# Reordering a two-part transformer block at four seams: the start, the first FFN, the gated mixer, the third FFN

## The chip, the cores and the metric

The kernel runs on one core of one Trainium2 chip. The metric is the device time of one execution in microseconds (us). The time before is the median of three runs, 1559.37 us (1559.15 to 1560.65).

## The reference, cut to what matters

A first block of two layers works on 256 tokens of width 1024, and a second block of two layers follows it. Each layer of the first block has an FFN, a mixer (a gated linear recurrence in layer 0, latent attention in layer 1), a second FFN and a gated embedding. The change touches these parts:

```python
def first_block(x, ...):
    for li in range(DEPTH):
        g = norm_gains[li]
        x = x + 0.5 * _swiglu(_rmsnorm(x, g[0]), ffn_w_in[li, 0], ffn_w_out[li, 0])
        h = _rmsnorm(x, g[1])
        x = x + (_hgrn2_mixer(h, ...) if li < N_A_LAYERS else _mla_mixer(h, ...))
        x = x + 0.5 * _swiglu(_rmsnorm(x, g[2]), ffn_w_in[li, 1], ffn_w_out[li, 1])
        gate = jax.nn.sigmoid(_rmsnorm(x, g[3]) @ ple_w_gate[li])
        x = x + gate * (p[li] @ ple_w_in[li])
        if li == N_A_LAYERS - 1:
            shared = _mla_shared_kv(x, positions, kv_norm_in, kv_w_down, ...)
```

The mixer of layer 0 takes its forget gate as `log(lb + (1 - lb) * sigmoid(f))` with lower bounds `lb` from a softmax, and sums these logarithms along the tokens. The second block starts from `mod = silu(c) @ w_ada + b_ada`, which depends on no token and is computed beside the FFNs.

## The kernel before

Activations lie transposed, features on the 128 partitions and 256 tokens along the row, as eight tiles of 128x256. Every float32 matmul with weights is done as three matmuls of split operands (`three`, L1081 to L1083): input low part by weight high part, input high by weight low, and high by high. So weights and inputs are split into a high part (`w_hi`, `xh`) and a low part (`w_lo`, `xl`).

Weights come in chunks of 1 MB, nearly all in two halves of 512 KB. For each half SP issues a DMA into `w_raw` (two buffers, NRAW = 2), ACT writes `w_hi` (`hi`, L700), and DVE writes `w_lo` (`lo`, L1774). `w_hi` and `w_lo` have four slots (NSLOT = 4), so `hi` of chunk c waits until PE has finished chunk c - 4, and SP may load chunk c only once `lo` of chunk c - 2 is done. A chunk is 48 matmuls of 128x256. The order in which each engine does all this is written by hand, one program per engine; they meet at semaphores only.

- **Start.** PE transposes the input `x` (`xtok`, L1242) and then 103 rows of small vectors (`rows0` into `vrow0`, L1246), among them all norm gains. DVE copies both out (L1903, L1908). ACT then makes `xh` = `X` times gain (`high`, L706), DVE `xl` (`low`, L1780). `rows0` is loaded from ACT's queue (L676).
- **FFN** (`ffn`, once per engine). Gate and up halves of a pair of chunks, then 1 / rms (`root` on ACT, L730; `inv` on DVE, L1803), then scale, silu, product, and the split of the hidden tile. The first pair is written out, ten more run in a hardware loop, and eleven chunks of the output matrix follow. Beside it, `modulate` multiplies parts of `w_ada` by `silu(c)` (`csf`) on DVE; POOL loads each part into one of two buffers when the part before the last is done (L543).
- **Small work of the first FFN** (`aside`). Behind the first pair DVE converts positions and constants, copies the other small vectors (L1912 to L1916), and computes `lb` (L1917 to L1927), for which ACT computes an `Exp` (L789). Then ACT makes `csf` (L792).
- **Gated mixer.** Four chunks give the forget gate, four the query. ACT takes eight logarithms (L813) and then splits the chunks ahead. DVE sums the logarithms with eight scans (L1962) and copies `rst` out of PSUM bank 3 (L1964); PE's fourth group of diagonal scores (L1289) needs that bank. Then come seven levels, each one chunk and 32 small matmuls (L1306).
- **Third FFN** (layer 1). Ahead of it lie the two chunks of `kv_w_down` ("kvd"). ACT takes squares of `X` (L896), then splits chunks kvd+3 and kvd+4, then makes `xh` for the FFN.

Of the kernel before, what the change touches and what calls it, by code (L numbers as in the profile page):

```python
# [129 lines left out]
def build(nc, io, known):  # L130
# [283 lines left out]
    def _(sp):  # L414
# [51 lines left out]

        sp.dma_start(xtok[:, :, :], io["x"][0].rearrange("(b p) n -> p b n", p=P)).then_inc(sem["x_landed"], 16)
# [201 lines left out]
    def _(act):  # L669
# [6 lines left out]
        act.dma_start(vrow0[0:103, :], io["rows0"]).then_inc(sem["gains_landed"], 16)  # L676
# [31 lines left out]
        def norm(nu, v, gain, s, free, late=()):  # L708

            if free is not None:  # L710
                act.wait_ge(*when(free))
            else:
                act.wait_ge(*when(("col", 0)))
            for m in range(4):
                high(nu, v, gain, m)
            if free is None:
                hi(1)
# [14 lines left out]
        def ffn(f, nu, v, gain, s, free, late=(), aside=None, before_out=None, summed=False):  # L732

            norm(nu, v, gain, None if summed else s, free, late)
# [15 lines left out]
            def first_pair():  # L750
                hi(c + AHEAD)
                hi(c + NSLOT)
                if s is not None:
                    root(s)
# [40 lines left out]
        ffn(0, 0, 0, g_norm(0, 0), 0, None, range(2, AHEAD), aside, load_late)  # L795


# [99 lines left out]
        hi(first["kvd"] + AHEAD)  # L897
        hi(first["kvd"] + 1 + AHEAD)

# [13 lines left out]
        ffn(2, 6, 4, g_norm(1, 0), 4, ("chunk", first["kvd"] - 1), (), latent_squares, latent_split, True)  # L913
# [149 lines left out]
    def _(pe):  # L1063
# [47 lines left out]
        def as_they_come(b, w, waits, xs=(xh, xl)):  # L1111

            for k in range(KD):
                pe.wait_ge(*when(waits(k)))
# [47 lines left out]
        def ffn(f, nu, s, aside=None, before_out=None):  # L1162
# [5 lines left out]
            def half(c, b, waits, it=None):  # L1168
                pe.wait_ge(lo_ready, 2 * (c + 1) + (0 if it is None else 8 * it))
                w = split(c, (KD, 256))  # L1170
# [65 lines left out]
        pe.wait_ge(sem["ident_landed"], 16)  # L1236
        pe.wait_ge(sem["x_landed"], 16)
# [7 lines left out]
        pe.wait_ge(sem["gains_landed"], 16)  # L1245
        nc.tensor.transpose(bank[4][:, 0:103], vrow0[0:103, :], ident[0:103, 0:103]).then_inc(*did(pe_groups, ("cols", 0)))  # L1246
        release[4] = ("col", 0)
# [515 lines left out]
    def _(dve):  # L1763
# [61 lines left out]
        def ffn(f, nu, v, gain, s, late=(), aside=None, before_out=None, add=None):  # L1825
# [10 lines left out]
            def pair(c, p, it=None):  # L1836
# [4 lines left out]
                if not looped:  # L1841
                    lo(c + AHEAD)
                    lo(c + NSLOT)
                    if s is not None:
                        inv(s)
# [4 lines left out]
                V.tensor_tensor(gate_t[:, p % 2, :, :], two(bank[b][:, :]), rep(rs[:, :], 2), ALU.mult).then_inc(*did(gate_scaled))  # L1850
                if looped:
# [22 lines left out]
            if aside is not None:  # L1874
# [24 lines left out]
        for m in range(4):  # L1899
            if m == 2:  # L1900
                lo(0)
            dve.wait_ge(*when(("xin", m)))
# [575 lines left out]
```

## Time and profile before

| what | value |
|---|---|
| median of three runs | 1559.37 us |
| the profiled execution | 1557.95 us |
| its span | 1556.1 us |
| PE busy | 1491.3 us (96%) |
| PE weight load busy | 1436.0 us (92%) |
| DVE busy | 1095.1 us (70%) |
| ACT busy | 766.3 us (49%) |
| POOL busy | 189.7 us (12%) |
| mean granted clock of TensorE | 0.979 |
| chain that ended last | PE 81%, DVE 12%, ACT 4%, DMA 2% |

The profiled execution is 1.85 us longer than its span, and 1.42 us shorter than the median. Busy shares are of the span; matmul ends are modelled, so idle time of PE is read from its waits. The granted clock is a share of 2.4 GHz; 0.5 would be 1.2 GHz throughout.

### The profile page before, as it was taken

The numbers are of one execution on the slowest core, as the hardware profiler recorded it, in microseconds if no ns is written. First come the engines' busy times: TensorE is split into PE (matmuls) and PEld (weight loads), VectorE is DVE, ScalarE is ACT, GpSimd is POOL, SyncE is SP. The second block draws the span as 40 slices with busy tenths as digits, with TensorE's granted clock in tenths as the row PEclk, the third lists the DMA queues.
The fourth block names the chain that finished last, engine by engine and source line by source line (L and its number), as shares of the span: only waits on it lengthen the run. The fifth ranks groups of instructions, "written<-read, shape, count | busy, mean of one in ns | idle before, by whom it ended". The sixth has DMA issues, their size and how long they took to land.

```text
span 1556.1 us, 31034 instructions
## 1 busy us (share of the span) xinstructions
PE 1491.3 (96%) x12371; PEld 1436.0 (92%) x12371; DVE 1095.1 (70%) x1566; ACT 766.3 (49%) x1149; POOL 189.7 (12%) x227
## 2 busy tenths in 40 slices
PE   6999998999999999999999999999996999989998
PEld 6999998999999998999999899999996996879867
DVE  5886568986896677876677755887568557395683
ACT  5554355465554356444454454544354436354472
POOL 1111013711331010101010001110012000010000
PEclk9999999999999999999999999999997998999999
DMA  7787743345787646766646135776653751066400
GB/s 226 230 271 231 246 147 124 90 128 162 236 271 229 211 136 191 246 219 215 217 129 177 55 122 173 233 251 218 223 160 108 208 149 55 1 181 186 125 1 28
DMA packets 219308, 264.86 MB, mean 170 GB/s; under 512 B 22253, under 2 KB 197325, under 8 KB 219213
## 3 DMA queue, kind: packets, MB, share of 16 engines
q1 hardware_dynamic: 209136, 234.58, 48.5%
q0 software_dynamic: 8960, 27.37, 5.3%
q10 hardware_dynamic: 1117, 1.57, 0.3%
q8 instruction: 68, 1.11, 0.3%
q14 instruction: 27, 0.22, 0.1%
HBM read 262.44 MB, written 1.05 MB: 169 GB/s over the span
## 4 chain that ended last, share of the span: by engine, by line
PE 81%; DVE 12%; ACT 4%; DMA 2%; issue 1%; POOL 0%; SPq 0%; DVEq 0%; ACTq 0%
PE twin L1081 24%; PE twin L1082 24%; PE twin L1083 24%; DVE w_lo L1774 3%; DMA w_raw<-in_ffn_w_in 1%; PE twin L1488 1%; PE twin L1700 1%; ACT w_hi L700 1%; DVE rs L1803 1%; DVE hg_s L1992 1%; PE twin L1502 1%; PE twin L1500 1%; PE twin L1662 1%; DVE hg_f L1974 1%; DVE sq L1973 1%
## 5 line engine op out<-in xcount | busy, mean ns | idle before, releaser
L700 ACT ACTIVATE w_hi<-w_raw 128x1024 fp32r<-128x1024 f32 (+1 forms) x452 | 453.6, 1038 | 459.3 <-PE twin L1083 279.9
L1081 PE MATMUL twin<-xh,w_lo 128*128 128x256 f32 x2312 | 653.5, 283 | 26.2 <-DVE xl L2260 15.0
L1774 DVE TENSOR_TENSOR w_lo<-w_raw,w_hi 128x1024 fp32r<-128x1024 f32 (+1 forms) x452 | 548.1, 1249 | 166.0 <-ACT w_hi L700 165.6
L1082 PE MATMUL twin<-xl,w_hi 128*128 128x256 f32 x2312 | 648.4, 280 | 0.0
L1083 PE MATMUL twin<-xh,w_hi 128*128 128x256 f32 x2312 | 648.2, 280 | 0.0
L1081 PEld LDWEIGHTS twin<-xh,w_lo 128*128 128x128 f32 x2312 | 440.3, 190 | 31.4 <-DVE xl L2260 16.1
L1082 PEld LDWEIGHTS twin<-xl,w_hi 128*128 128x128 f32 x2312 | 439.6, 190 | 1.5 <-issue 1.2
L1083 PEld LDWEIGHTS twin<-xh,w_hi 128*128 128x128 f32 x2312 | 438.1, 189 | 0.2
L1081 PE MATMUL twin<-hh,w_lo 128*128 (+1 forms) x704 | 195.6, 278 | 0.0
L1082 PE MATMUL twin<-hl,w_hi 128*128 (+1 forms) x704 | 195.2, 277 | 0.0
L1083 PE MATMUL twin<-hh,w_hi 128*128 (+1 forms) x704 | 195.2, 277 | 0.0
L543 POOL DMA_DIRECT2D mod_raw<-in_w_ada x128 | 68.9, 542 | 527.4 <-DVE mod_acc L1823 401.2
L1081 PEld LDWEIGHTS twin<-hh,w_lo 128*128 128x128 f32 x704 | 132.9, 189 | 0.0
L1082 PEld LDWEIGHTS twin<-hl,w_hi 128*128 128x128 f32 x704 | 132.2, 188 | 0.0
L1083 PEld LDWEIGHTS twin<-hh,w_hi 128*128 128x128 f32 x704 | 132.1, 188 | 0.0
L1823 DVE SCALAR_TENSOR_TENSOR mod_acc<-mod_raw,csf,mod_acc 128x384 f32<-128x384 f32 x112 | 65.2, 617 | 39.7 <-DMA mod_raw<-in_w_ada 39.4
L622 POOL TENSOR_TENSOR sq<-sq 128x1024 f32<-128x1024 f32 x7 | 16.9, 2408 | 394.3 <-ACT sq L722 394.3
L706 ACT ACTIVATE xh<-X,col 128x256 fp32r<-128x256 f32 x72 | 32.0, 500 | 49.8 <-DVE X L1797 27.8
L665 POOL TENSOR_TENSOR y<-y,rs 128x512 f32<-128x512 f32 x4 | 6.9, 1738 | 343.5 <-DVE rs L1803 343.5
L1850 DVE TENSOR_TENSOR gate_t<-twin,rs 128x512 f32<-128x512 f32 x44 | 30.2, 687 | 26.1 <-PE twin L1083 26.0
L1858 DVE TENSOR_TENSOR up_t<-twin,rs 128x512 f32<-128x512 f32 x44 | 30.2, 686 | 23.6 <-PE twin L1083 23.6
L1081 PE MATMUL twin<-w_hi,xl 128*128 128x256 f32 x160 | 45.5, 285 | 0.0
(363 smaller groups left out, 2077.4 us busy)
## 6 DMA issues: line engine op xcount, KB each, us to landing
w_raw<-in_ffn_w_in SPq DMA_DIRECT2D x176, 512.0 KB, 4.7
w_raw<-in_ffn_w_out SPq DMA_DIRECT2D x88, 512.0 KB, 4.2
w_raw<-in_w_in SPq DMA_DIRECT2D x52, 512.0 KB, 4.7
mod_raw<-in_w_ada POOLq DMA_DIRECT2D x128, 192.0 KB, 4.4
w_raw<-in_a_w_in SPq DMA_DIRECT2D x32, 512.0 KB, 4.2
w_raw<-in_ple_w_gate SPq DMA_DIRECT2D x16, 512.0 KB, 4.2
w_raw<-in_b_w_out SPq DMA_DIRECT2D x16, 512.0 KB, 3.7
w_raw<-in_w_out SPq DMA_DIRECT2D x16, 512.0 KB, 4.5
```

The costliest lines, as they stand in the source:

```text
L543: pool.dma_start(mod_raw[:, n % 2, :], io["w_ada_2"][l][P * k:P * (k + 1), col:col + MOD_COLS]).then_inc(sem[f"mod_landed{n % 2}"], 16)
L622: G.tensor_tensor(sq[:, 0:4, :], sq[:, 0:4, :], sq[:, 4:8, :], ALU.add).then_inc(*did(pool_steps))
L700: A(w_hi[:, c % NSLOT, cols], w_raw[:, c % NRAW, cols], ACT.Copy).then_inc(*did(hi_ready))
L706: A(xh[:, k, :], X[:, k, :], ACT.Copy, scale=gain(k)).then_inc(*did(act_steps, ("xh", nu, k)))
L1081: mm(out, lhs[1], rhs[0], start=start, stop=False, skip_group_check=skip)
L1082: mm(out, lhs[0], rhs[1], start=False, stop=False, skip_group_check=skip)
L1083: return mm(out, lhs[0], rhs[0], start=False, stop=stop, skip_group_check=skip)
L1488: last = nc.tensor.transpose(bank[4 + h][:, dst * P:(dst + 1) * P], p[:, h, src * P:(src + 1) * P], ident)
L1774: V.tensor_tensor(w_lo[:, c % NSLOT, cols], w_raw[:, c % NRAW, cols], f32(w_hi[:, c % NSLOT, cols]), ALU.subtract).then_inc(*did(lo_ready))
L1823: V.scalar_tensor_tensor(acc, raw, cs, acc, ALU.mult, ALU.add).then_inc(sem["mod_steps"], 1)
L1850: V.tensor_tensor(gate_t[:, p % 2, :, :], two(bank[b][:, :]), rep(rs[:, :], 2), ALU.mult).then_inc(*did(gate_scaled))
L1858: V.tensor_tensor(up_t[:, p % 2, :, :], two(bank[b + 1][:, :]), rep(rs[:, :], 2), ALU.mult).then_inc(*did(up_scaled))
```

## The change

1. **Start.** `rows0` is issued by SP ahead of everything, not by ACT. PE transposes it before `x`. DVE copies the gains out first; two of four copies of `X` go to ACT. Both halves of chunk 0 are split between the parts of the input, and PE waits for each half of the chunk on its own.
2. **First FFN.** `root` and `inv` come ahead of the splits of chunk 4. The vector copies of `aside` follow the first gate tile on DVE; the transposes for them come ahead of the sums on PE. The computation of `lb` moves into the FFN's output part (`bounds`).
3. **Gated mixer.** The chunk splits and the logarithms alternate, split first, two logarithms after each; `rst` is copied before the scans.
4. **Third FFN.** Four parts of `xh` and `xl`, chunk kvd+3, four parts, chunk kvd+4.

The diff, cut to its core:

```diff
+        sp.dma_start(vrow0[0:103, :], io["rows0"]).then_inc(sem["gains_landed"], 16)
         sp.dma_start(xtok[:, :, :], io["x"][0].rearrange("(b p) n -> p b n", p=P)).then_inc(sem["x_landed"], 16)
...
-        act.dma_start(vrow0[0:103, :], io["rows0"]).then_inc(sem["gains_landed"], 16)
...
+        def evict(m):
+            act.wait_ge(*when(("xin", m)))
+            A(X[:, 2 * m:2 * m + 2, :], two(bank[m][:, :]), ACT.Copy).then_inc(*did(act_steps, ("x", 0, m)))
+        def norm(nu, v, gain, s, free, late=(), mid=None):
+            act.wait_ge(*when(free))
             for m in range(4):
+                if free == ("col", 0) and m == 1:
+                    evict(1)
+                    hi(0, None, [0])
+                if free == ("col", 0) and m == 2:
+                    evict(3)
+                    hi(0, None, [1])
                 high(nu, v, gain, m)
+                if mid is not None and m == 1:
+                    hi(mid)
...
             def first_pair():
                 hi(c + AHEAD)
-                hi(c + NSLOT)
-                if s is not None:
-                    root(s)
+                if f:
+                    hi(c + NSLOT)
+                root(s)
+                if f == 0:
+                    hi(c + NSLOT)
...
-        hi(0)
         load_others()
         def aside():
-            act.wait_ge(*when("lb_shift"))
-            A(small[:, 16:32], small[:, 0:16], ACT.Exp).then_inc(*did(act_steps, "lb_exp"))
             act.wait_ge(*when(("col", 1)))
             A(csf[:, :], col1[:, 80:88], ACT.Silu).then_inc(*did(act_steps, "csf"))
+        def bounds(q):
+            load_late(q)
+            if q == 3:
+                act.wait_ge(*when("lb_shift"))
+                A(small[:, 16:32], small[:, 0:16], ACT.Exp).then_inc(*did(act_steps, "lb_exp"))
...
-        for h in range(HEADS_A):
-            A(hg_a[:, h, :], hg_a[:, h, :], ACT.Ln, bias=lb[:, h:h + 1], scale=oml[:, h:h + 1]).then_inc(*did(act_steps, ("ln", h)))
         for j in range(4):
             hi(c0 + 4 + j + AHEAD)
+            for h in (2 * j, 2 * j + 1):
+                A(hg_a[:, h, :], hg_a[:, h, :], ACT.Ln, bias=lb[:, h:h + 1], scale=oml[:, h:h + 1]).then_inc(*did(act_steps, ("ln", h)))
...
-        hi(first["kvd"] + AHEAD)
-        hi(first["kvd"] + 1 + AHEAD)
-        ffn(2, 6, 4, g_norm(1, 0), 4, ("chunk", first["kvd"] - 1), (), latent_squares, latent_split, True)
+        ffn(2, 6, 4, g_norm(1, 0), 4, ("chunk", first["kvd"] - 1), [first["kvd"] + 1 + AHEAD], latent_squares, latent_split, True, first["kvd"] + AHEAD)
...
             for k in range(KD):
+                if halves_of is not None and k % 4 == 0:
+                    pe.wait_ge(lo_ready, 2 * halves_of + 1 + k // 4)
                 pe.wait_ge(*when(waits(k)))
...
+            if f == 0:
+                aside()
             if s is not None:
                 sums(s)
-            if aside is not None:
+            if f and aside is not None:
                 aside()
...
                 V.tensor_tensor(gate_t[:, p % 2, :, :], two(bank[b][:, :]), rep(rs[:, :], 2), ALU.mult).then_inc(*did(gate_scaled))
+                if f == 0 and not looped:
+                    aside()
+                    lo(c + NSLOT)
...
+        def first_norm():
+            evict(0)
+            low(0, g_norm(0, 0), 0)
+            evict(2)
+            lo(0, None, [0])
+            low(0, g_norm(0, 0), 1)
+            lo(0, None, [1])
+            low(0, g_norm(0, 0), 2)
+            low(0, g_norm(0, 0), 3)
+            for c in range(1, AHEAD):
+                lo(c)
...
+        dve.wait_ge(*when("rst"))
+        V.tensor_copy(rst[:, :], two(bank[3][:, 0:T])[:, :, 0:1].rearrange("p a n -> p (a n)")).then_inc(*did(dve_steps, "rst_copy"))
         for h in range(HEADS_A):
             dve.wait_ge(*when(("ln", h)))
             V.tensor_tensor_scan(hg_b[:, h, :], const[:, C_RESET:C_RESET + T], hg_a[:, h, :], 0.0, ALU.mult, ALU.add).then_inc(*did(dve_steps, "scans"))
-        dve.wait_ge(*when("rst"))
-        V.tensor_copy(rst[:, :], two(bank[3][:, 0:T])[:, :, 0:1].rearrange("p a n -> p (a n)")).then_inc(*did(dve_steps, "rst_copy"))
...
+        def third_norm():
+            for m in range(4):
+                low(6, g_norm(1, 0), m)
+                if m == 1:
+                    lo(first["kvd"] + AHEAD)
+            lo(first["kvd"] + 1 + AHEAD)
```

What stands in a row on DVE at the start of the program, before:

```order
L1903 COPY X<-twin 128x512 x2
L1774 TENSOR_TENSOR w_lo<-w_raw,w_hi 128x1024 x2
L1903 COPY X<-twin 128x512 x2
L1905 MEMSET small 128x1
L1906 MEMSET small 128x1
L1908 COPY col_62<-twin 128x103
L1780 SCALAR_TENSOR_TENSOR xl<-X,col_62,xh 128x256 x8
L1774 TENSOR_TENSOR w_lo<-w_raw,w_hi 128x1024 x8
```

And with the change (`col_62` holds the gains, `twin` are PSUM banks):

```order
L1918 MEMSET small 128x1
L1919 MEMSET small 128x1
L1921 COPY col_62<-twin 128x103
L1925 COPY X<-twin 128x512
L1796 SCALAR_TENSOR_TENSOR xl<-X,col_62,xh 128x256 x2
L1925 COPY X<-twin 128x512
L1790 TENSOR_TENSOR w_lo<-w_raw,w_hi 128x1024
L1796 SCALAR_TENSOR_TENSOR xl<-X,col_62,xh 128x256 x2
L1790 TENSOR_TENSOR w_lo<-w_raw,w_hi 128x1024
L1796 SCALAR_TENSOR_TENSOR xl<-X,col_62,xh 128x256 x4
L1790 TENSOR_TENSOR w_lo<-w_raw,w_hi 128x1024 x6
```

The gains moved to the head, chunk 0's two halves moved in between the parts of the input, and two copies of `X` left for ACT.

ACT in the gated mixer, from the last sigmoid on, before:

```order
L809 ACTIVATE hg_a<-hg_a 128x512
L813 ACT_TABLE_LOAD
L813 ACTIVATE hg_a<-hg_a,lb,oml 128x256 x8
L700 ACTIVATE w_hi<-w_raw 128x1024 x8
L824 ACT_TABLE_LOAD
```

And with the change:

```order
L822 ACTIVATE hg_a<-hg_a 128x512
L700 ACTIVATE w_hi<-w_raw 128x1024 x2
L828 ACT_TABLE_LOAD
L828 ACTIVATE hg_a<-hg_a,lb,oml 128x256 x2
L700 ACTIVATE w_hi<-w_raw 128x1024 x2
L828 ACTIVATE hg_a<-hg_a,lb,oml 128x256 x2
L700 ACTIVATE w_hi<-w_raw 128x1024 x2
L828 ACTIVATE hg_a<-hg_a,lb,oml 128x256 x2
L700 ACTIVATE w_hi<-w_raw 128x1024 x2
L828 ACTIVATE hg_a<-hg_a,lb,oml 128x256 x2
L837 ACT_TABLE_LOAD
```

The first chunk split moved ahead of all eight logarithms and their table load, which stays a single one.

ACT before the third FFN, before:

```order
L896 ACTIVATE sq<-X 128x512 x4
L700 ACTIVATE w_hi<-w_raw 128x1024 x4
L706 ACTIVATE xh<-X,col_62 128x256 x8
L700 ACTIVATE w_hi<-w_raw 128x1024 x4
L730 ACT_TABLE_LOAD
```

And with the change:

```order
L909 ACTIVATE sq<-X 128x512 x4
L706 ACTIVATE xh<-X,col_62 128x256 x4
L700 ACTIVATE w_hi<-w_raw 128x1024 x2
L706 ACTIVATE xh<-X,col_62 128x256 x4
L700 ACTIVATE w_hi<-w_raw 128x1024 x6
L739 ACT_TABLE_LOAD
```

The parts of `xh` moved ahead of four chunk halves, half of them with one chunk between.

## Rows read from the trace of the kernel before

**Rows 1.** Waits of PE, whole kernel: us in total, times, longest.
```profile
PE twin L1081 <- DVE xl L1780: 5.7, 2, 3.3
...
PE twin L1081 <- DVE w_lo L1774: 4.4, 2, 2.4
```

**Rows 2.** Timeline of the start: start us, us, engine, line, [idle before <- releaser].
```profile
6.48 3.65 PE L1242 MATMUL twin<-const,xtok 128*128 128x128 f32 x16 [6.48 <-DMA xtok<-in_x]
7.60 0.69 DVE L1903 COPY X<-twin 128x512 f32<-128x512 f32 x1 [7.60 <-PE twin L1242]
...
13.25 0.43 PE L1246 MATMUL twin<-const,vrow 103*128 103x103 f32 x1 [3.12 <-DMA vrow<-in_rows]
...
14.87 3.30 ACT L706 ACTIVATE xh<-X,col 128x256 fp32r<-128x256 f32 x8 [2.74 <-DVE col L1908]
...
16.04 0.55 PE L1081 MATMUL twin<-xh,w_lo 128*128 128x256 f32 x1 [2.36 <-DVE xl L1780]
```

**Rows 3.** DMA queues, 6 to 8 us: packets, MB, share of 16 engines.
```profile
q1 hardware_dynamic: 711, 0.71, 107.3%
q10 hardware_dynamic: 28, 0.01, 2.8%
```

**Rows 4.** DMA queues, 4 to 6 us.
```profile
q10 hardware_dynamic: 66, 0.03, 4.6%
```

**Rows 5.** Timeline of DVE in the first FFN.
```profile
43.60 0.69 DVE L1871 TENSOR_TENSOR hl<-hid_t,hh 128x512 fp32r<-128x512 f32 x1 [0.70 <-ACT hh L759]
...
46.99 0.75 DVE L1820 TENSOR_SCALAR mod_acc<-mod_raw,csf 128x384 f32<-128x384 f32 x2 [0.71 <-ACT csf L792]
50.44 0.92 DVE L1820 TENSOR_SCALAR mod_acc<-mod_raw,csf 128x384 f32<-128x384 f32 x2 [2.69 <-DMA mod_raw<-in_w_ada]
...
51.87 2.35 DVE L1774 TENSOR_TENSOR w_lo<-w_raw,w_hi 128x1024 fp32r<-128x1024 f32 x2
```

**Rows 6.** Timeline of PE in the first FFN.
```profile
54.28 0.39 PE L1081 MATMUL twin<-xh,w_lo 128*128 128x256 f32 x1 [2.40 <-DVE w_lo L1774]
```

**Rows 7.** Timeline of ACT in the gated mixer.
```profile
234.86 4.05 ACT L813 ACTIVATE hg_a<-hg_a,lb,oml 128x256 f32<-128x256 f32 x8
238.81 3.88 ACT L700 ACTIVATE w_hi<-w_raw 128x1024 fp32r<-128x1024 f32 x4
```

**Rows 8.** Timeline of DVE in the gated mixer.
```profile
239.90 2.36 DVE L1774 TENSOR_TENSOR w_lo<-w_raw,w_hi 128x1024 fp32r<-128x1024 f32 x2 [6.56 <-ACT w_hi L700]
...
253.28 4.75 DVE L1962 TENSOR_TENSOR_SCAN hg_b<-const,hg_a 128x256 f32<-128x256 f32 x8
```

**Rows 9.** Timeline of PE in the gated mixer.
```profile
242.40 0.36 PE L1081 MATMUL twin<-xh,w_lo 128*128 128x256 f32 x1 [1.99 <-DVE w_lo L1774]
...
258.14 1.94 PE L1289 MATMUL twin<-hg_q,hg_k 128*128 128x128 f32 x8 [2.84 <-DVE rst L1964]
...
275.60 3.68 PE L1306 MATMUL twin<-sq 128*128 128x64 f32 x32
...
284.83 3.68 PE L1306 MATMUL twin<-hg_f 128*128 128x64 f32 x32
...
304.23 5.41 PE L1306 MATMUL twin<-hg_f 128*128 128x64 f32 x32 [0.98 <-DVE hg_f L1974]
```

**Rows 10.** Timeline of ACT before the third FFN.
```profile
591.79 3.16 ACT L700 ACTIVATE w_hi<-w_raw 128x1024 fp32r<-128x1024 f32 x3
...
597.30 3.29 ACT L706 ACTIVATE xh<-X,col 128x256 fp32r<-128x256 f32 x8
...
606.71 2.01 ACT L700 ACTIVATE w_hi<-w_raw 128x1024 fp32r<-128x1024 f32 x2 [4.23 <-PE twin L1083]
```

**Rows 11.** Timeline of PE before the third FFN.
```profile
592.27 3.61 PE L1095 MATMUL twin<-sq,ones 128*128 128x256 f32 x16
599.19 0.36 PE L1081 MATMUL twin<-xh,w_lo 128*128 128x256 f32 x1 [3.30 <-DVE xl L1780]
```

**Rows 12.** Busy us (x instructions) of PE, PEld, DVE, ACT, POOL; PEclk, DMA share, GB/s.
```profile
600.00:610.00 10.00, 10.00 (x75) 10.00 (x75) 6.28 (x9) 5.75 (x7) 0.00 (x0) 0.85 0.60 195
```

More of the change, by code:

```diff
@@ L706, in high @@
                 A(xh[:, k, :], X[:, k, :], ACT.Copy, scale=gain(k)).then_inc(*did(act_steps, ("xh", nu, k)))
[L708 to L713, printed above, removed]
-            for m in range(4):
+        def evict(m):
[3 more added lines that the diff above has]
+            act.wait_ge(*when(free))
+            for m in range(4):
+                if free == ("col", 0) and m == 1:
[4 more added lines that the diff above has]
+                    hi(0, None, [1])
                 high(nu, v, gain, m)
-            if free is None:
+                if mid is not None and m == 1:
+                    hi(mid)
+            if free == ("col", 0):
                 hi(1)
@@ L730, in root, with ffn @@
             A(std[:, :], bank[sums_bank(s)][:, 0:T], ACT.Sqrt, bias=eps[:, :], scale=1.0 / D).then_inc(*did(act_steps, ("std", s)))
-        def ffn(f, nu, v, gain, s, free, late=(), aside=None, before_out=None, summed=False):
-            norm(nu, v, gain, None if summed else s, free, late)
+        def ffn(f, nu, v, gain, s, free, late=(), aside=None, before_out=None, summed=False, mid=None):
+            norm(nu, v, gain, None if summed else s, free, late, mid)
             c = first[f"in{f}"]
@@ L1168, in half @@
             def half(c, b, waits, it=None):
+                w = split(c, (KD, 256))
+                if waits and f == 0:
+                    return as_they_come(b, w, xwait(nu), xs, c)
                 pe.wait_ge(lo_ready, 2 * (c + 1) + (0 if it is None else 8 * it))
-                w = split(c, (KD, 256))
                 if waits:
@@ L1873, in ffn @@
             pair(c, 0)
-            if aside is not None:
+            if f and aside is not None:
                 aside()
@@ L1896, in ffn @@
                     before_out(q)
[L1899 to L1902, printed above, removed]
-            V.tensor_copy(X[:, 2 * m:2 * m + 2, :], two(bank[m][:, :])).then_inc(*did(dve_steps, ("x", 0, m)))
         V.memset(small[:, 50:51], 0.0).then_inc(*did(gate_scaled))
@@ L1916, in aside, with bounds @@
                 V.tensor_copy(col[:, 0:cnt], bank[4 + n][:, 0:cnt]).then_inc(*did(dve_steps, ("col", n)))
-            V.tensor_max(small[:, 32:40], col0[:, 64:72], col0[:, 72:80]).then_inc(*did(dve_steps))
-            dve.wait_ge(*did.last)
-            V.tensor_tensor(two(small[:, 0:16]), two(col0[:, 64:80]), rep(small[:, 32:40], 2), ALU.subtract).then_inc(*did(dve_steps, "lb_shift"))
+        def bounds(q):
+            if q == 1:
+                V.tensor_max(small[:, 32:40], col0[:, 64:72], col0[:, 72:80]).then_inc(*did(dve_steps))
+                dve.wait_ge(*did.last)
+                V.tensor_tensor(two(small[:, 0:16]), two(col0[:, 64:80]), rep(small[:, 32:40], 2), ALU.subtract).then_inc(*did(dve_steps, "lb_shift"))
+                return
             dve.wait_ge(*when("lb_exp"))
@@ L2101, in _ @@
         ple(0, 4, 3, 3)
-        lo(first["kvd"] + AHEAD)
-        lo(first["kvd"] + 1 + AHEAD)
         def latent():
```

23 lines of the change are left out of this document (13 added, 10 removed).

## The prediction

> **What bounds the kernel now.** I read the page first: PE is busy for 96% of the span and carries 81% of the chain that ended last, so a change can only pay where PE waits or where its clock is low. The list of PE's waits comes next. Two of its lines belong here: waits on `xl` of L1780, 5.7 us in two, and on `w_lo`, 4.4 us in two [rows 1]. I then opened the timeline at each wait the diff comes near, and found four places. At the start PE begins its first chunk at 16.04 [rows 2]. In the first FFN it stands still for 2.40 us before 54.28 [rows 6]. In the gated mixer it waits 1.99 us before 242.40 and 2.84 us before 258.14 [rows 9]. Before the third FFN it waits 3.30 us, to 599.19 [rows 11]. Everything else that the change moves lies on engines with room. About 0.2% (3.1 us) is what a measurement of this kernel can tell from no change.
>
> **The start.** Before, the gains hold up the chain: `rows0` is on chip only by 13.25, x by 6.48, and `xh` starts at 14.87 [rows 2]. With the change the gains come first, and the chain hangs on x, on chip at L: first group of transposes 1.12 (7.60 - 6.48), DVE's copy 0.69, two `xh` 0.82 (3.30 / 8 each) [rows 2], ACT's copy of the second group, one chunk half to `w_hi` 0.97 (3.88 / 4) [rows 7], the same half to `w_lo` 1.18 (2.36 / 2) [rows 8]. ACT's copy has no row: between one `xh` of half its size (0.41) and two (0.82) I take 0.7, near DVE's own 0.69. With 0.2 for handing over, PE starts at L + 5.7.
>
> The question is L. `rows0` now stands in SP's queue ahead of x. Between 6 and 8 us the queue that carries it (queue 10) moved 28 packets while queue 1 moved 711, 44 for each of 16 engines [rows 3]. A queue served by all engines in turn with the other would not have moved so few; 28 packets in 2 us (71 ns each) fit one engine that alternates between its own 28 small packets and 28 of the weights at 45 ns. So all 103 rows go through one engine, and the 1/16 of x that this engine carries waits behind them. This agrees with a rule of the Trainium skill ("DMA: Bandwidth & Descriptors", section on why a DMA increments its semaphore by 16): the number of engines is the largest up to 16 that divides the row count, and 103 is prime. By it a table padded to 112 rows would keep x where it was; the sum here does not need it.
>
> A packet of this queue took 22 ns (4.6% of 32 engine-us over 66 packets) to 32 ns (2.8% over 28) [rows 4, 3], so 103 in a row take 2.3 to 3.3 us. Part of them lay beside x already, hence 2.4, near the lower end. The ends: 0.2 us if the rows spread over 16 engines (103 / 16 x 32 ns), 7.4 us at the mixed pace of 71 ns. L = 6.48 + 2.4 = 8.9, and PE starts at 14.6 instead of 16.04: **1.4 us**. Between the ends it is a gain of 3.6 or a loss of 3.6 us. Chunk 0's low parts now come later, which delays the load of chunk 2 by up to 4 us; PE needs that chunk at about 28, after two chunks and the sums, and by the order above ACT and DVE reach it at about 22.
>
> **The first FFN.** PE waits for `w_lo` of the seventh chunk, which DVE writes from 51.87 [rows 5]. DVE is late there for three reasons in a row: the split of the first hidden tile ends at 44.3, the small work fills the time to 46.99, and between parts of `w_ada` it waits 2.69 us for a load that POOL issues only when DVE has used the first part [rows 5]. The change takes the small work out of this row. The copies (about 0.9 us of short operations) now run ahead of it, while ACT is still busy with the first pair; `Exp` with its table load goes to the output part, so `csf` follows at once. That brings the row forward by about 2.4 us. `root` ahead of chunk 4's splits brings it forward further, since before it stood behind a transfer. The 2.69 us stay. The gap closes if DVE gains 2.40 + 1.4 = 3.8 us; adding the order of `root` I get 5 to 6. So the whole 2.40 goes: **2.4 us**. The lower bound is 0, if `root` gives nothing and PE waits again by what it gained; no more than 2.40 is there. What is late next is the eighth chunk, with about 2 us of room. The added `Exp`, its table load and the `lb` operations cost nothing: in the output part ACT and DVE spend about 2 and 2.4 us of a chunk's 5.5 on splits, three chunks ahead of PE; without that cover about 2.5 us.
>
> **The gated mixer.** PE waits 1.99 us for the `w_lo` that DVE starts at 239.90 after 6.56 us of idling for ACT [rows 8, 9]. ACT had eight logarithms (4.05 us from 234.86) ahead of the splits at 238.81 [rows 7]. Put first, and ahead of the table load, the split starts at about 233.6, and DVE's part ends by 237; PE gets to it at 240.4. Gain 1.99 us. PE then does its `rst` transposes and column sums, and DVE's scans follow them, ready at 251.4 instead of 253.28 [rows 8], a small copy later than PE's gain: 1.8 us. The 2.84 us wait for `rst` [rows 9] goes too, but does not count. PE gets free earlier and waits again, before the first level, for the scans and what POOL, ACT and DVE make of them. Levels run at 9.23 us (284.83 - 275.60), and by 304.23 PE waits for DVE anyway [rows 9]. So DVE's 1.8 us counts: **1.8 us**; ends 0 (PE's clock falls in the new waits, and PE becomes what ends last) and 2.0. Covered at nothing: logarithms 3 to 8 come later by up to 6 us, still ahead of the scans at 251.4.
>
> **The third FFN.** PE's sums end at 592.27 + 3.61 = 595.88; it waits to 599.19 for `xh`, which ACT starts at 597.30 behind four chunk halves [rows 10, 11]. One of those halves waits for its DMA. With the change the first four parts are there by about 594, one chunk is split, and the rest of `xh` ends at about 597.2; PE needs it from 595.88 + 2.8. So it starts at once: 3.3 us. Then the clock: the granted share between 600 and 610 is 0.85, with 75 matmuls [rows 12], and the chunk begun at 599.19 ends at 606.71 (ACT's next split waits for that) [rows 10], 7.5 us where a level's chunk takes 5.55 (284.83 - 275.60 - 3.68) [rows 9]. Without the wait there is no fall: the chunk ends at 601.4. **5.3 us**; ends 3.3 (the clock falls anyway) and 5.3. The moved splits: kvd+3 is done by 597 and needed at 601.4, kvd+4 by 601 and needed at 607; the loads behind them start up to 2 us later and are needed 10 us later.
>
> **Sum.** 1.4 + 2.4 + 1.8 + 5.3 = 10.9 us. The profiled execution took 1557.95 us (span 1556.1), so 1547.05; the median stands 1.42 us above it, and I forecast 1559.37 - 10.9 = 1548.5.
>
> **Rivals.**
> - *x is not held up* (0.2 instead of 2.4 us). The start gives 3.6: 13.1 in all, 1546.3. For it: x's own time on that engine already contained some of these packets. Against: the 28 packets [rows 3].
> - *The gains land no earlier.* If `rows0` takes as long from SP, `xh` starts at 14.87 as before, and now 0.82 + 0.7 + 0.97 + 1.18 lie ahead of PE: 18.5, a loss of 2.5 us. In all 7.0: 1552.4. Against: nothing stands ahead of it in the queue. The Trainium skill ("DMA: Bandwidth & Descriptors", section "Issuing engines are not separate DMA queues") says that a change of issuer saves only issue time; the measured delay, though, came from alternating with weights on one engine.
> - *The mixer gives nothing.* POOL, ACT and DVE fall into another pattern: 9.1, 1550.3.
> - *Slower: PE's clock stays low through the levels.* PE now waits ahead of several levels, with small matmuls between. The low granted level doubles a turn of 9.23 us [rows 9]. It decides from about 1.5 turns on: 10.9 + 3.1 = 14.0 us, over 9.23. Four turns cost 37 us less 10.9: 1585. Against: each turn holds a chunk of 48 dense matmuls, as before. The Trainium skill ("TensorE: Matmul & The Clock Gate", section "A second HAM failure mode") describes short idles between groups that make the clock swing.
>
> **How the numbers follow.** Forecast 0.62, x on time 0.17, gains late 0.10, nothing in the mixer 0.08, slower 0.03. The predicted time is that of the forecast. The range 1545.5 to 1552.5 takes in the first rival and the third, and most of the second. All but the slow case lie over 3.1 us below the present time; for small parts failing together I give 0.02 to no change: faster 0.95, same 0.02, slower 0.03.
>
> **What would show it.** First x transpose at about 8.9 and first chunk at 14.6; L near 6.9 or 13 would speak for the first two rivals. No wait of PE on `w_lo` near 50 or 240, none on `xl` near 585, and granted clock 1.00 after it. A new wait of PE before the first level, and one before the fifth. The forecast is wrong if the third FFN gives under 3 us, or if the levels show a granted clock near 0.5.

## The result, and the profile after

Over eight runs each, the changed kernel takes 1544.56 us (median; 1538.06 to 1548.29) and the kernel before 1551.59 us (1547.94 to 1560.65). The ratio is 0.9941, 95% interval 0.9914 to 0.9969: **about 9.1 us faster**. (The two medians alone lie 7.0 us apart, a ratio of 0.9955, also inside the interval.) The forecast, 10.9 us of 1559.37, is a ratio of 0.9930 and lies inside that interval. The forecast time of 1548.5 us is 3.9 us too long all the same, and the range 1545.5 to 1552.5 misses by 0.9 us.

The profiled execution of the changed kernel took 1538.57 us (span 1536.7). At the start, the timeline of PE and then of ACT:

```profile
6.05 0.41 PE L1254 MATMUL twin<-const,vrow 103*128 103x103 f32 x1 [6.05 <-DMA vrow<-in_rows]
8.82 3.68 PE L1261 MATMUL twin<-const,xtok 128*128 128x128 f32 x16 [2.36 <-DMA xtok<-in_x]
16.04 0.36 PE L1091 MATMUL twin<-xh,w_lo 128*128 128x256 f32 x1 [3.54 <-ACT X L710]
```

```profile
10.77 1.28 ACT L706 ACT_TABLE_LOAD   x1 [10.77 <-DVE X L1925]
12.06 0.91 ACT L706 ACTIVATE xh<-X,col 128x256 fp32r<-128x256 f32 x2
```

The rows are there at 6.05 instead of 13.25 and x at 8.82 instead of 6.48 [rows 2]; `xh` starts 2.8 us earlier, yet PE's first chunk starts at 16.04 in both kernels. In the first FFN, DVE:

```profile
41.85 0.74 DVE L1836 TENSOR_SCALAR mod_acc<-mod_raw,csf 128x384 f32<-128x384 f32 x2
46.15 0.92 DVE L1836 TENSOR_SCALAR mod_acc<-mod_raw,csf 128x384 f32<-128x384 f32 x2 [3.56 <-DMA mod_raw<-in_w_ada]
...
47.58 2.35 DVE L1790 TENSOR_TENSOR w_lo<-w_raw,w_hi 128x1024 fp32r<-128x1024 f32 x2
```

These answer to [rows 5]: the same `w_lo` comes at 47.58 instead of 51.87, and PE no longer waits for it [rows 6]. In the gated mixer, first ACT and DVE, then PE, then the ten microseconds behind (columns as in [rows 12]):

```profile
230.92 2.01 ACT L700 ACTIVATE w_hi<-w_raw 128x1024 fp32r<-128x1024 f32 x2
232.95 1.28 ACT L828 ACT_TABLE_LOAD   x1
```

```profile
248.45 4.76 DVE L1997 TENSOR_TENSOR_SCAN hg_b<-const,hg_a 128x256 f32<-128x256 f32 x8
...
323.04 0.69 DVE L2047 COPY hg_x<-twin 128x512 f32<-128x512 f32 x1 [1.43 <-PE twin L1340]
```

```profile
258.52 6.71 PE L1322 MATMUL twin<-hg_f 128*128 128x64 f32 x32 [3.12 <-DVE hg_f L2007]
```

```profile
260.00:270.00 10.00, 10.00 (x51) 10.00 (x51) 9.79 (x10) 6.21 (x7) 10.00 (x8) 0.54 0.00 0
```

The waits of [rows 9] at 242.40, 258.14 and 304.23 are gone. In their place PE waits 3.12 us ahead of level 0 and runs behind it at a granted share of 0.54, near the lower of its two levels (1.2 GHz). The scans start 4.83 us earlier than before [rows 8], and the copy `hg_x` that ends the levels comes at 323.04 instead of 330.73. Before the third FFN, PE, and the row that answers to [rows 12]:

```profile
588.68 2.54 PE L1105 MATMUL twin<-sq,ones 128*128 128x256 f32 x11
590.87 0.47 PE L1091 MATMUL twin<-xh,w_lo 128*128 128x256 f32 x1
```

```profile
600.00:610.00 10.00, 10.00 (x91) 10.00 (x90) 8.28 (x8) 7.09 (x8) 0.00 (x0) 1.00 0.72 222
```

No wait, and a granted clock of 1.00 where [rows 11, 12] show 3.30 us and 0.85.

The two spans differ by 19.4 us, not by 9. At least a part of the rest is no part of the change. Here are stretches of the long loops, first in the kernel before and then in the changed one:

```profile
40.00:200.00 160.00, 157.60 (x1390) 157.40 (x1390) 116.65 (x149) 75.73 (x89) 16.01 (x30) 1.00 0.75 243
390.00:490.00 100.00, 100.00 (x885) 100.00 (x884) 86.93 (x106) 51.97 (x60) 28.18 (x36) 1.00 0.77 244
970.00:1060.00 90.00, 90.00 (x766) 90.00 (x766) 73.63 (x91) 47.72 (x56) 10.68 (x20) 1.00 0.76 245
```

```profile
390.00:490.00 100.00, 100.00 (x853) 100.00 (x852) 85.58 (x101) 49.90 (x58) 28.21 (x36) 1.00 0.76 243
600.00:700.00 100.00, 100.00 (x885) 100.00 (x884) 82.05 (x101) 52.22 (x61) 11.75 (x22) 1.00 0.77 245
970.00:1060.00 90.00, 90.00 (x797) 90.00 (x796) 77.50 (x94) 46.96 (x55) 10.30 (x20) 1.00 0.79 258
```

PE is busy throughout at a granted clock of 1.00, and still does 885 matmuls in 100 us in one case and 853 in the other: some 4% apart. Between 390 and 490 the kernel before is the faster, between 970 and 1060 the changed one.

### The profile page after: what moved, and what is told of

It reads as the page before. It is cut to its first block, busy times and chain, and to the rows that moved or that the text cites. A ratio compares the mean times of both kernels' runs of the same rounds, so it can differ in the third digit from the quotient of the medians.

```text
span 1536.7 us, 31034 instructions
## 1 busy us (share of the span) xinstructions
PE 1477.1 (96%) x12371; PEld 1423.4 (93%) x12371; DVE 1089.0 (71%) x1564; ACT 765.3 (50%) x1150; POOL 187.4 (12%) x227
## 3 DMA queue, kind: packets, MB, share of 16 engines
q10 hardware_dynamic: 1013, 1.52, 0.3%
## 4 chain that ended last, share of the span: by engine, by line
PE 84%; DVE 9%; ACT 4%; DMA 2%; issue 1%; POOL 0%; SPq 0%; DVEq 0%; ACTq 0%
PE twin L1091 25%; PE twin L1092 24%; PE twin L1093 24%; DVE w_lo L1790 2%; PE twin L1322 2%; PE twin L1504 1%; PE twin L1716 1%; DVE rs L1819 1%; ACT w_hi L700 1%; PE twin L1518 1%; PE twin L1516 1%; PE twin L1105 1%; PE twin L1678 1%; DVE sC L2242 1%; PE twin L1627 1%
## 5 line engine op out<-in xcount | busy, mean ns | idle before, releaser
L1092 PE MATMUL twin<-w_lo,xh 128*128 128x256 f32 x160 | 45.3, 283 | 0.0
```

The source lines that it names most:

```text
L1092: mm(out, lhs[0], rhs[1], start=False, stop=False, skip_group_check=skip)
```

## Experiments: the start

The first chunk's start did not move, and this is the theory why: the chunk depends on x, whose part on one DMA engine stands behind the 103 rows; and ACT's table load, of which the forecast knew nothing, eats what was won. In the kernel before it lay under a wait; now it is first in line when DVE's first group of x is there.

**s1_table** loads the table early:

```
 act.wait_ge(*when("memsets"))
+A(std[:, 0:1], eps[:, :], ACT.Copy)
 ffn(0, 0, 0, g_norm(0, 0), 0, ("col", 0), ...)
```

> The changed kernel with one tiny ACT copy (one column of std) ahead of the first norm, so that the ACT table load of 1.28 us, which in the changed kernel's trace stands at 10.77 behind the wait for x, runs while ACT waits for x. Theory A (the table load is the term my sum of the start lacked): the first chunk starts 1.3 us earlier, at about 14.8 instead of 16.04, with the first x transpose unmoved at 8.8. Rival B (PE is held by ACT's copy of x or by the chunk half, with the table load covered by them): the first chunk starts at 16.0 as before.

**s2_rows** cuts the rows so that they spread (and PE waits for both pieces):

```
-sp.dma_start(vrow0[0:103, :], io["rows0"])
+sp.dma_start(vrow0[0:96, :], io["rows0"][0:96, :])
+sp.dma_start(vrow0[96:103, :], io["rows0"][96:103, :])
```

> The changed kernel with rows0 loaded in two pieces, 96 rows and 7 rows, in place of 103. Theory A (all 103 rows go through one DMA engine, and that engine's share of x waits behind them): the first x transpose moves from 8.8 to 6.5 to 7.0, and the first chunk from 16.0 to about 14. Rival B (x is late because anything stands ahead of it in SP's queue, or because the other small loads now run beside it): the first x transpose stays at 8.5 to 9.

**s3_both** has both edits.

> The changed kernel with both: the tiny ACT copy and rows0 in pieces of 96 and 7 rows. Theory A: the first chunk starts at L + 5.7 with L about 6.8, so at 12.5, 3.5 us ahead of the changed kernel, and the chain stays ahead into the first FFN; the median is about 3.5 us under that of the changed kernel and some 13 us (0.8%) under the kernel before. Rival B: the gain at the start is lost in the first FFN, since DVE reaches the seventh chunk's low parts no earlier and PE waits there by 1 to 2 us again; then the gain is 1.5 to 2.5 us.

The first chunk's row on PE in s1, s2 and s3, after the row of x's transposes:

```profile
9.07 3.60 PE L1262 MATMUL twin<-const,xtok 128*128 128x128 f32 x16 [2.43 <-DMA xtok<-in_x]
15.02 0.36 PE L1092 MATMUL twin<-xh,w_lo 128*128 128x256 f32 x1 [2.35 <-DVE xl L1797]
```

```profile
6.92 3.48 PE L1262 MATMUL twin<-const,xtok 128*128 128x128 f32 x16 [3.32 <-DMA xtok<-in_x]
14.14 0.55 PE L1092 MATMUL twin<-xh,w_lo 128*128 128x256 f32 x1 [3.74 <-ACT X L711]
```

```profile
6.83 3.39 PE L1263 MATMUL twin<-const,xtok 128*128 128x128 f32 x16 [3.26 <-DMA xtok<-in_x]
12.75 0.36 PE L1093 MATMUL twin<-xh,w_lo 128*128 128x256 f32 x1 [2.52 <-ACT X L711]
```

From x's first transpose to the first chunk it is 7.22 us in the changed kernel and in s2, 5.95 in s1 and 5.92 in s3: the table's 1.28 us. And x comes 1.90 us earlier with the rows in 96 + 7. The two add up, 3.3 us. The packets of the rows show the single engine: in the changed kernel the 103 of them, 512 bytes each, run from 1.74 to 5.24 us, one behind the other and never more than two at a time (34 ns each); in s2 they are done from 1.78 to 2.42 us, up to 11 at a time. The Trainium skill ("DMA: Bandwidth & Descriptors", section "Why a DMA increments its semaphore by 16 and not by 1") lets 96 rows spread over 16 engines and 103 over one. The trace agrees, with PE at the rows at 3.20 us in s2 (3.16 in s3) instead of 6.05. In s3 PE has no wait of over 0.5 us between 20 and 70 us, so rival B of its expectation, that the first FFN takes the gain back, falls. The whole kernel: 1545.44 and 1544.06 us for s1 and s2, one run each, too few to tell anything. s3 has a median of 1535.64 us (1532.17 to 1546.81), a ratio of 0.9894 (0.9862 to 0.9927) to the kernel before.

## Experiments: what differs between runs of one kernel

**s4_again** is the changed kernel, **s11_before_again** the kernel before, **s13_both_again** the kernel of s3; nothing is altered in any.

> The changed kernel again, unaltered. Theory A (the scatter of runs of one kernel comes from PE's pace in its hardware loops, 87 or 91 matmuls in 10 us, which changes from execution to execution): in this profile other stretches than in the first one (380 to 490, 720 to 790, 1060 to 1140 us) show 87, and the times again scatter over some 8 to 10 us. Rival B (the pace belongs to the program's places): the same three stretches show 87, and only the whole time moves.

> The kernel before, unaltered, for a second profile. Theory A, the matmuls of the long stretches run at one of two paces (87 or 91 in 10 us at granted clock 1.00), which change from execution to execution: the stretches at 87 lie elsewhere than in the first profile (600 to 800, 970 to 1070, from 1150 us), and everything else is where it was: first sigmoid to hg_x 110.2 us (109.7 to 110.7), sums to gate of the third FFN 6.9 us, PE's waits equal to 0.3 us. Rival, the paces belong to the kernel: the same stretches at 87.

> The kernel of s3_both again, unaltered, on the chip and between the runs of s12, so that the two can be compared. Theory A, the two edits at the start (rows in 96 + 7, the table loaded early) are worth 3.3 us of the first chunk's start and no more; its larger gain of 1.0894 - 1 per cent is then in part the luck of its paces: ratio to the kernel before 0.990 to 0.993, first chunk 12.7 us, from the first sigmoid to hg_x 105.2 to 105.8 us, and the stretches at 87 matmuls in 10 us elsewhere than in s3_both's profile (there only 380 to 400 and 700 to 790 us). Rival, an earlier start also keeps PE at the faster pace: ratio under 0.990 again and again fewer than 20 slices at 87.

(The "1.0894 - 1 per cent" stands for 1 - 0.9894, 1.06 per cent.) s4: median 1547.79 us, ratio 0.9947 (0.9918 to 0.9977). s11: 1553.79 us. s13: 1543.57 us, ratio 0.9924 (0.9897 to 0.995). Two stretches of s3 and the same two of s13:

```profile
40.00:200.00 160.00, 160.00 (x1414) 160.00 (x1414) 115.60 (x146) 75.54 (x91) 15.43 (x30) 1.00 0.72 237
600.00:700.00 100.00, 100.00 (x885) 100.00 (x884) 82.37 (x105) 50.63 (x60) 11.73 (x22) 1.00 0.75 243
```

```profile
40.00:200.00 160.00, 160.00 (x1361) 160.00 (x1360) 110.49 (x135) 69.68 (x80) 15.77 (x30) 1.00 0.73 238
600.00:700.00 100.00, 100.00 (x851) 100.00 (x851) 79.25 (x97) 50.00 (x58) 10.67 (x20) 1.00 0.76 239
```

The same program, all time busy, a granted clock of 1.00, and 53 and 34 matmuls fewer: at 113 ns each that is 9.8 us of the 13.2 us between the spans (1530.4 and 1543.6). From one start to the next it is 113.3 ns at the faster pace and 117.8 ns at the slower one, in the long loops of all profiles. A slice of 10 us shows 90 to 92 or 86 to 88 matmuls then (those that lie across its ends are counted with it), seldom another number. Of slices in which PE is busy throughout, s3 has 18 of the slower kind and s13 has 57; the changed kernel 41 and s4 55; the kernel before 47 and s11 43. As far as slices of 10 us show it, the pace changes where a loop begins or ends. Of seven stretches that I compared, one differs between the two profiles of the kernel before (from 730 us, 87 and 90 to 91 in 10 us), two between s3 and s13, four between the changed kernel and s4. So the rival, that a stretch's pace belongs to the kernel, nearly holds for the kernel before and falls with the other two, and s11 was expected to differ more than it did. An early start does not keep the faster pace either (s13). A stretch's pace can change between executions of one program, and no difference of a few microseconds between two profiles means anything until it is placed beside the change. What draws them was not found.

The waits differ between executions too, by more than the 0.3 us that was expected of s11. PE's wait for `w_lo` in the first FFN is 1.54 us there instead of 2.40, the one for `rst` in the mixer 4.47 instead of 2.84, and a new one of 2.45 stands ahead of the end of the levels. From the first sigmoid to `hg_x` it is 111.1 us and not 110.2. Before the third FFN PE waits 2.96 us in s11, nearly the 3.30 of [rows 11], but this time the clock does not fall behind the wait, where [rows 12] show 0.85 and 75 matmuls:

```profile
600.00:610.00 10.00, 10.00 (x87) 10.00 (x86) 7.44 (x11) 6.75 (x9) 0.00 (x0) 1.00 0.77 237
```

Between 570 and 580 us it is the same: a granted 0.83 in the kernel before but not in s11, and in s4 but not in the first profile of the changed kernel, 1.00 in the other two.

## Experiments: the mixer

The stretch is measured in two pieces, free of the paces elsewhere: from the mixer's first sigmoid on ACT to the start of DVE's scans, and from there to the first `hg_x`. Before, 32.77 + 77.45 = 110.22 us (s11: 32.98 + 78.09); changed, 30.59 + 74.59 = 105.18 us, 105.2 to 105.8 in s1 to s4 and 106.2 in s13. **The third seam gave about 5 us and not 1.8.** The first piece is the less certain one: 30.6 to 31.6 us in the profiles that have the new order of the logarithms, 32.8 and 33.0 in the two of the kernel before.

**s5_logs_first** puts the logarithms back, **s6_rst_last** the copy:

```
+for h in range(HEADS_A):
+    A(hg_a[:, h, :], ..., ACT.Ln, ...)
 for j in range(4):
     hi(c0 + 4 + j + AHEAD)
-    for h in (2 * j, 2 * j + 1):
-        A(hg_a[:, h, :], ..., ACT.Ln, ...)
```

> The changed kernel with one half of the third seam undone: all eight logarithms of the gated mixer stand again ahead of the four pairs of halves of ACT (w_hi 4 to 7). What the stretch costs is read from the first sigmoid of the mixer (hg_k<-hg_a on ACT) to the first copy hg_x on DVE, in two pieces, split where the scans start: before 32.8 + 77.5 = 110.2 us, changed 30.6 + 74.6 = 105.2 us (105.2 to 105.8 in the four profiles of changed kernels). Theory A, DVE is the engine that bounds the levels (it has no idle time from the scans to hg_x in either kernel), and the logarithms only set when its scans start: here the first piece is 32.3 to 33.0 again and the second stays at 74.6. Theory B, the order of ACT also sets how the levels fall on DVE and POOL, since w_raw comes free later and the transfers run late (ACT waited 16.3 us for w_raw in this stretch before and 3.0 us in the changed kernel): the first piece is 32.8 and the second 77 or more, with most of the 1.5 us multiplications of DVE (beside POOL) back in levels 2 to 4, and ACT waiting over 8 us for w_raw. The whole kernel 2 us (A) or 5 us (B) longer, inside the scatter of single runs.

> The changed kernel with the other half of the third seam undone: the copy of rst stands again behind the eight scans on DVE, so bank 3 comes free only at their end. PE stood 2.8 us for it before. Both theories: PE waits again, 3.5 to 5 us at the first products of the blocks, ahead of the chunk, and the wait of 3.1 us before level 0 is gone or under 1 us, so that level 0 starts within 1.5 us of where it does in the changed kernel against the end of the scans. Theory A, DVE bounds the levels: from the start of the scans to hg_x 74.6 to 75.6 us. Theory B', the place of the copy is what makes the second piece long (77.5 us before): 77 us or more. First piece 30.4 to 31.1 us by both.

s5: 33.2 + 74.6 = 107.8 us; s6: 30.7 + 77.3 = 108.0 us. Each half of the seam has its own piece: the order of the logarithms 2.6 us ahead of the scans (theory A; 1.6 to 2.6 by the spread of the first piece), the place of the copy 2.7 us behind them (theory B'). The whole kernels had ratios of 0.999 (0.9945 to 1.0034) and 0.9984 (0.995 to 1.0019), intervals too wide to size parts of 3 us. PE waited 1.9 us for the copy, not 3.5 to 5.

Why the copy acts so far behind itself is seen on DVE. Groups of its instructions between 250 and 325 us by form, with busy time, mean ns of one and idle time, in s6 and then in the changed kernel:

```profile
L1790 DVE TENSOR_TENSOR w_lo<-w_raw,w_hi 128x1024 fp32r<-128x1024 f32 x12 | 18.6, 1590 | 0.0
L2007 DVE TENSOR_TENSOR hg_f<-hg_f,hg_q 128x512 f32<-128x512 f32 x8 | 10.2, 1279 | 0.0
...
L2006 DVE TENSOR_TENSOR sq<-sq,hg_k 128x512 f32<-128x512 f32 x8 | 8.8, 1104 | 0.0
```

```profile
L1790 DVE TENSOR_TENSOR w_lo<-w_raw,w_hi 128x1024 fp32r<-128x1024 f32 x12 | 19.8, 1692 | 0.0
...
L2007 DVE TENSOR_TENSOR hg_f<-hg_f,hg_q 128x512 f32<-128x512 f32 x8 | 8.5, 1060 | 0.0
...
L2006 DVE TENSOR_TENSOR sq<-sq,hg_k 128x512 f32<-128x512 f32 x8 | 7.2, 894 | 0.0
```

A multiplication of DVE takes 0.68 us by itself and mostly 1.52 us while POOL runs its differences. Of those between the scans and `hg_x`, 15 take over 1.3 us in s6 and 16 in the kernel before, 9 in the changed one. DVE is idle there for 0.2 us in s6 and for 1.7 us in the changed kernel, which also waits 1.43 us for PE at `hg_x` itself. The Trainium skill ("GPSIMD Engine Reference", section "Specifications") says that POOL shares its SBUF interfaces with VectorE for instructions with two SBUF inputs; these have two, and the trace agrees: mostly 1.52 against 0.68 us. What decides how they lie is probably how late PE is: ACT's exponentials wait for PE's levels and POOL for the exponentials: by the waits, ACT stands 22.6 us for PE's levels in the changed kernel (12.4 + 10.2) and 3.8 us in s6. That chain is argued from the waits and was not tried by itself.

That makes DVE look like the bound. Three more runs tested it.

**s9_level0_later** keeps PE busy with another chunk ahead of level 0:

```
+            if n == 1:
+                level(0)
-            level(n)
+            if n > 0:
+                level(n)
```

> The changed kernel with level 0 of the gated mixer put behind the second chunk of its loop on PE instead of the first; DVE, ACT and POOL keep their orders. The second chunk is split by 248.4 us in the changed kernel's profile, and the factors of level 0 are there at 258.5 and 261.4 us, so PE finds both and its wait of 3.1 us at level 0 and the low clock behind it (51 matmuls in the 10 us from 260 against 90) are gone. Theory A, DVE bounds the levels: from the start of the scans to hg_x it stays at 74 to 76 us, PE's waits appear elsewhere in the levels, and nothing of the 3.1 + 4 us comes back. Theory B, PE's wait and clock are what the stretch costs: hg_x comes 3 us or more earlier against the scans (71.6 us or less). Theory C, the place of level 0 on PE sets how POOL's differences fall beside DVE's multiplications (a level done earlier lets ACT and POOL run on, and DVE's multiplications take 1.5 us instead of 0.68 beside POOL): 77 us or more, as in s6.

75.5 us (theory A said 74 to 76), and 16 slow multiplications. PE's wait and the low clock ahead came back elsewhere:

```profile
285.02 2.00 PE L1322 MATMUL twin<-hg_f 128*128 128x64 f32 x16 [1.64 <-DVE hg_f L2010]
288.15 3.63 PE L1322 MATMUL twin<-hg_f 128*128 128x64 f32 x16 [1.13 <-DVE hg_f L2010]
```

Behind them the granted clock is 0.75 (290 to 300 us, 68 matmuls). Freeing PE gives nothing; ratio 0.9946 (0.9919 to 0.9974).

**s10_v_on_act** takes 3.4 us of work off DVE (on s3's kernel):

```
-    V.tensor_scalar(hg_v[:, t, ...], bank[4 + j][...], rst[:, t:t + 1], None, ALU.mult)
+    A(hg_v[:, t, ...], bank[4 + n][...], ACT.Copy, scale=rst[:, t:t + 1])
```

> The kernel of s3_both with the values' eviction (hg_v, four pairs of 0.86 us on DVE in the levels) moved to ACT, which is busy 35 of these 72 us: activation Copy with the column of rst as scale. Theory A, DVE bounds the levels: from the scans to hg_x 74.6 - 3.4 = 71.2 us (70.5 to 72), the kernel 3 us below s3_both's median of 1535.6 us. Theory B, PE bounds them: still 74.6 us. Theory C, the phase of POOL against DVE changes more than what was moved: outside 70 to 73 us, with another number of multiplications at 1.5 us (9 of the first 32 in the changed kernel, 16 before).

74.4 us, with 13 slow multiplications instead of 9: theory A is refuted, as 3.4 us less work for DVE gave 0.2. Theory B, that PE bounds the levels of this kernel, said 74.6 and fits. Ratio 0.9916 (0.9885 to 0.9947), median 1540.12 us.

**s12_v_and_level0** does both.

> The kernel of s10 (values evicted by ACT) with level 0 behind the second chunk on PE as in s9. Theory D, PE and DVE both bound the levels within a microsecond of each other, so that neither s9 (PE freed of 3.1 us of wait and a low clock, 75.5 us) nor s10 (DVE freed of 3.4 us, 74.4 us) gave anything alone: the two together give 2 to 4 us, from the scans to hg_x 70.5 to 72.5 us, with no wait of PE over 1 us in the levels and the clock at 1.00. Rival E, the clock's fall and POOL's place beside DVE move with whatever is changed and take it back: 74 us or more. The kernel's median by D 1532 to 1534 us where s3_both gives 1535.6 us, with medians of this size scattering by 2 us; by E the same as s3_both.

74.9 us, with 18 slow multiplications, and PE waiting 3.4 us in four pieces: theory D is refuted, E stands. Ratio 0.9937 (0.9914 to 0.9961), median 1545.03 us. Each time that PE or DVE is relieved, more of DVE's work falls beside POOL's. From the scans to `hg_x` it is 74.2 to 75.5 us in twelve of the profiles and 77.3 to 78.1 us in the three with the copy of `rst` behind the scans. The copy's 2.7 us is shown, by s6; that nothing else shortened the stretch is shown too.

What holds it near 74.5 us can be read from the waits, though no run shortens it. In the changed kernel and in s10 it is PE: behind its wait of 3.12 us ahead of level 0 and the slow ten microseconds, PE waits for nothing up to `hg_x`, the starts of levels 1 to 6 lie at 24.2 and 69.9 us after the start of the scans in the one and at 24.0 and 69.8 in the other, and DVE waits for PE at `hg_x`, 1.43 and 1.26 us. In the kernel before, s6, s9 and s12 it is DVE: it has no idle time of over 0.3 us anywhere in the stretch, and PE waits for it. There the number of slow multiplications counts, and it is 15 to 18. So the change moved the bound from DVE to PE, with DVE 1.4 us ahead of it at `hg_x`. The number alone does not give the time (16 slow ones are 75.5 us in s9, 15 are 77.3 in s6).

## Experiments: the first and the third FFN

**s8_ffn1_undone** puts the small work back behind the first pair, with `Exp` and the bounds in it, and chunk 4's splits ahead of `root`:

```
-                if f:
-                    hi(c + NSLOT)
-                root(s)
-                if f == 0:
-                    hi(c + NSLOT)
+                hi(c + NSLOT)
+                root(s)
```

> The changed kernel with the second seam alone undone: in the first FFN the small products stand again behind the first pair, the exponential and the shift of the bounds ahead of them, and the chunk c+NSLOT is split before the root and the reciprocal. Rows and x still come in the new order. Theory A, the small work was what made w_lo late: PE stands again for w_lo near 50 us, 1.5 to 2.5 us, and the clock falls once after it. Rival, the gap is gone since the start is 0 to 2 us different and other work of DVE decides: no PE wait over 0.5 us between 20 and 70 us. The mixer and the third FFN as in the changed kernel by both (first sigmoid to hg_x 105.2 to 105.8 us, sums to gate 3.3 us).

The wait is back, and DVE's `w_lo` is late as before (51.81):

```profile
54.22 0.39 PE L1087 MATMUL twin<-xh,w_lo 128*128 128x256 f32 x1 [1.50 <-DVE w_lo L1784]
```

74 matmuls instead of 90 lie between 50 and 60 us: 1.8 us. The clock stays at 1.00, so the part of the expectation on it was wrong. Ratio 0.9951 (0.9926 to 0.9976).

**s7_third_undone** puts the two chunks' splits back ahead of the parts of x:

```
+hi(first["kvd"] + AHEAD)
+hi(first["kvd"] + 1 + AHEAD)
-ffn(2, 6, 4, ..., [first["kvd"] + 1 + AHEAD], ..., True, first["kvd"] + AHEAD)
+ffn(2, 6, 4, ..., (), ..., True)
```

> The changed kernel with the fourth seam alone undone: w_hi and w_lo of the two late chunks stand again ahead of the parts of x for the third FFN. Theory A, the seam gave what the terms say: from the start of the sums of squares to the first matmul of the gate chunk 6.9 us instead of 3.3 us, PE standing 2 to 3 us there, a granted clock of about 0.85 in the next 10 us instead of 1.00, and the two together 5 to 6 us. Rival, the difference between the two profiles there is drift of the run and not the order: the gap stays at 3.3 us and the clock at 1.00.

```profile
593.74 0.55 PE L1093 MATMUL twin<-xh,w_lo 128*128 128x256 f32 x1 [2.91 <-DVE xl L1798]
```

```profile
590.00:600.00 10.00, 7.09 (x34) 6.67 (x33) 7.96 (x13) 6.14 (x11) 0.00 (x0) 0.66 0.79 247
```

From the sums to the gate chunk it is 6.52 us (587.22 to 593.74) against 3.27 us (587.60 to 590.87), and behind it, at a granted 0.66 up to 600 us, the chunk's 48 matmuls take 8.32 us instead of 5.64: theory A, 3.25 + 2.68 = 5.9 us. By the two profiles of the kernel before, from the start of the sums to the end of that chunk, it is 5.3 us with the fall of the clock and, in s11, 3.4 us without it. Ratio 0.9977 (0.9945 to 1.001).

## Why the prediction missed, step by step

- **The base** is the step that failed. "The median stands 1.42 us above it, and I forecast 1559.37 - 10.9" took three runs for the kernel's level. These three lie at 1559.15 to 1560.65 us, five more at 1547.94 to 1551.74, and the median of the eight is 1551.59 us; four later sets have 1557.17, 1554.44, 1555.18 and 1553.02 us, and single runs lie between 1547.3 and 1568.3 us. So the base was 7.8 us too high. The gain, 10.9 us, was 3.9 too large against the 7.0 us between the medians, which hid half of it; from a base of 1551.59 the forecast would have been 1540.7 us. The ratio was right to about 0.1%, and the range held the uncertainty of the four terms but nothing for the pace of the matmuls. The prediction took 0.2% for what a measurement of this kernel can tell; the median of three runs was off by 0.5%.
- **The start**: L = 8.9 and one engine for the rows were right (x at 8.82; at 6.83 to 7.17 with 96 + 7). The term, 1.4 us, was 0: the sum of steps behind L left out the table load of 1.28 us in front of ACT's first activation, which in the trace of before stood where nobody waited. s1 and s3 give it back, and with it gone PE starts at L + 5.9, where the sum had 5.7. The two rivals on x and on the gains fell by these same rows.
- **The first FFN**: 2.4 us forecast; PE's wait is gone. It is 1.5 us (1.8 us of matmuls) in the run that undoes the seam and 1.54 in s11, so the 2.40 of the one profile was more than usual. Its reasons hold: the second part of `w_ada` still waits for its load, 3.56 us where it was 2.69.
- **The mixer**: 1.8 us forecast, 5.0 us measured; "The 2.84 us wait for `rst` goes too, but does not count" is the wrong step. The logarithms gave their part (1.6 to 2.6 us by s5, for 1.8), and the wait of PE ahead of level 0 came as foretold. But the copy of `rst` was worth 2.7 us more by s6. That this came through POOL's place beside DVE is argued from the 15 and 9 slow multiplications, not shown by a run of its own. The forecast also took DVE for the engine that ends the levels; in the changed kernel it is PE. The foreseen wait ahead of the fifth level was absent.
- **The third FFN**: 5.3 us forecast, 5.9 us by the run that undoes it, wait and clock both as described. But the clock does not fall in every execution (s11), and there the seam is worth 3.4 us. That is near the forecast's lower end of 3.3, which had another reason: a clock that falls with the change as well.
- **The slower rival**: the clock fell once, behind the wait at level 0, for about ten microseconds, and rose during the next chunk.

By the undone seams, and the two profiles for the mixer, the change is worth 0 + 1.8 + 5.0 + 5.9 = 12.7 us, and 10.2 us where the clock does not fall; the timed runs say 9.1 us (4.8 to 13.3 by the interval). The forecast's 10.9 us fits both. That is in part luck: its errors in the mixer (3.2 too little) and at the start (1.4 too much) offset each other in part.

## What to carry to other kernels

Before forecasting a time, see how far runs and their sets lie apart, and put that into the range beside the terms; forecast the ratio first. When an instruction is moved to the head of a chain, look for what it brings along, such as a table load that was hidden. And a copy of 0.13 us can be worth 2.7 us, and 3.4 us of work almost nothing: see first which engine the others wait for at the end of the stage, undo parts one at a time, and measure between landmarks inside it. One profile shows a wait, but not that the clock falls behind it every time; take a second one before the price of it goes into a sum. The best version here, s3's, is the changed kernel with its rows in 96 + 7 and the table loaded early: 0.9894 and 0.9924 of the kernel before in two sets.

## What the runs showed of the hardware

- At a granted clock of 1.00, dense 256-column matmuls, each with a weight load, start 113.3 or 117.8 ns apart over whole loops, and which loops have which varies between executions of one program (s3 and s13). The Trainium skill ("TensorE: Matmul & The Clock Gate", section "Back-to-back issue gap") gives columns / 2.4 + 2.5 ns for a matmul by itself; worked out from it, an estimate, that is 109 ns here. Both paces are slower than that.
- The clock can fall behind a wait of PE in one execution and not in another: it is 0.85 behind 3.30 us before the third FFN in the kernel before, 0.66 behind 2.91 us in s7, and 1.00 behind 2.96 us in s11.
- DVE's 128x512 multiplication of two operands in SBUF takes 0.68 us, and mostly 1.52 us beside POOL.
- 103 rows in one transfer were on chip at 6.0 us and held x back by 1.9 us; as 96 + 7 they were there at 3.2 us.
